# Diffusion backbone step: convolution diagonals in 32 operations, half of the convolution eviction on VectorE, two blocks' norm outputs on GpSimd

### Which function is being tuned?

```python
def layer_norm(x, g, b):
    xf = x.astype(jnp.float32)
    mu = jnp.mean(xf, -1, keepdims=True)
    var = jnp.mean(jnp.square(xf - mu), -1, keepdims=True)
    return ((xf - mu) * lax.rsqrt(var + LN_EPS)).astype(x.dtype) * g + b

def modulate(x, shift, scale):
    return x * (1 + scale) + shift

def conv_module(u, gate, conv_w, conv_b, norm_g, norm_b):
    h = u * jax.nn.sigmoid(gate)
    h = depthwise_conv(h, conv_w, width=31) + conv_b
    return jax.nn.silu(layer_norm(h, norm_g, norm_b))

def conv_pool_mixer(x, ...):
    proj = x @ w_in                      # u, gate, hp
    a = conv_module(u, gate, ...)
    b = pool_module(hp, ...)
    return jnp.concatenate([a, b], -1) @ w_out

# every sub-layer: x <- layer_norm(ALPHA * x + gate * f(modulate(x, shift, scale)))
# order: FFN (0), mixer (1), FFN (2), FFN (3), attention (4), FFN (5)
```

### What does the change do?

Each of the four operations that make diagonals, 4096 columns long, becomes eight of 512 columns, with one semaphore increment behind the eighth. For token blocks 1 and 2 the second half's convolution bank is evicted by VectorE, with a semaphore of its own. For block 0 of sub-layer 1's norm and block 2 of sub-layer 3's norm, GpSimd makes the eight `H` outputs, and ScalarE makes only `X`. VectorE's order in the mixer is rearranged so that its evictions stand between its norm operations. The core of the diff:

```diff
+POOL_INPUT = ((1, 0), (3, 2))
     def h_ready(self, sub, c, tb):
+        if (sub - 1, tb) in POOL_INPUT:
+            return self.ln_input.at((sub - 1, tb, c))
         return self.ln_out.at((sub - 1, tb, c))
...
     def dve_ln_norm(self, e, sub, tb, c):
         if c >= 3:
             e.wait_ge(*self.ln_out.at((sub, tb, c - 3)))
+            if (sub, tb) in POOL_INPUT:
+                e.wait_ge(*self.ln_input.at((sub, tb, c - 3)))
...
     def act_ln_out(self, e, sub, tb, c):
-        e.activation(out=self.H[:, c, sl], in_=t, func=AF.Identity, scale=self.FV[:, 2 * sub + 2, r, c:c + 1],
-                     bias=self.FV[:, 2 * sub + 3, r, c:c + 1])
+        if (sub, tb) not in POOL_INPUT:
+            e.activation(out=self.H[:, c, sl], in_=t, func=AF.Identity, scale=self.FV[:, 2 * sub + 2, r, c:c + 1],
+                         bias=self.FV[:, 2 * sub + 3, r, c:c + 1])
...
+    def pool_ln_input(self, e, sub, tb, c):
+        r = 1 if tb < 2 else 0
+        e.wait_ge(*self.ln_norm.at((sub, tb, c)))
+        e.tensor_scalar(out=self.H[:, c, tokens(sub, tb)], in0=self.ln_tile(sub, tb, c), scalar1=self.FV[:, 2 * sub + 2, r, c:c + 1],
+                        scalar2=self.FV[:, 2 * sub + 3, r, c:c + 1], op0=ALU.mult, op1=ALU.add).then_inc(*self.ln_input.up((sub, tb, c)))
...
     def pool_mixer(self, e):
         for i in range(4):
-            taps = self.VEC[:, CO_CW + 64 * i:CO_CW + 64 * (i + 1)]
-            e.tensor_tensor(out=self.DG[:, i, :].rearrange("p (k c) -> p k c", c=64), in0=self.IDB.unsqueeze(1).to_broadcast([128, 64, 64]),
-                            in1=taps.unsqueeze(2).to_broadcast([128, 64, 64]), op=ALU.mult).then_inc(*self.dg_done.up(i))
+            for n in range(8):
+                taps = self.VEC[:, CO_CW + 64 * i + 8 * n:CO_CW + 64 * i + 8 * n + 8]
+                o = e.tensor_tensor(out=self.DG[:, i, 512 * n:512 * n + 512].rearrange("p (k c) -> p k c", c=64),
+                                    in0=self.IDB.unsqueeze(1).to_broadcast([128, 8, 64]), in1=taps.unsqueeze(2).to_broadcast([128, 8, 64]), op=ALU.mult)
+            o.then_inc(*self.dg_done.up(i))
         e.wait_ge(*self.filled.at(('pw', 3, 2)))
         for slot in (0, 1, 2, 3, 6):
             self.pool_w13(e, 1, slot)
+        for c in range(KC):
+            self.pool_ln_input(e, 1, 0, c)
...
     def pe_conv(self, e, i, tb):
-            b[half], was = self.banks.take(('cv', i, tb, half), self.conv_out, (i, tb, half, 1))
+            if half and tb:
+                b[half], was = self.banks.take(('cv', i, tb, half), self.conv_out_v, (i, tb, 1))
+            else:
+                b[half], was = self.banks.take(('cv', i, tb, half), self.conv_out, (i, tb, half, 1))
...
+    def dve_conv(self, e, i, tb):
+        e.wait_ge(*self.filled.at(('cv', i, tb)))
+        out, src, bias = self.conv_views(i, tb, 1)
+        for r in range(2):
+            rows = slice(64 * r, 64 * r + 64)
+            e.tensor_scalar(out=out[:, :, :, r], in0=src[rows], scalar1=bias[rows], scalar2=None, op0=ALU.add).then_inc(*self.conv_out_v.up((i, tb, r)))
...
     def act_conv(self, e, i, tb):
-        for half in range(2):
+        for half in range(1 if tb else 2):
...
     def dve_mixer(self, e):
-        self.dve_ln_var(e, 'conv', 0)
-        for c in range(4):
-            self.dve_ln_norm(e, 'conv', 0, c)
+        e.wait_ge(*self.dt_done.at(3))
+        for i, tb in self.CV[1]:
+            self.dve_conv(e, i, tb)
+            if i == 0:
+                self.dve_ln_var(e, 'conv', 0)
+            else:
+                self.dve_ln_norm(e, 'conv', 0, i - 1)
+        self.dve_ln_norm(e, 'conv', 0, 3)
...
-        for n in range(5):
-            self.dve_ln_part(e, 1, 0, n, self.FIVE)
+        e.wait_ge(*self.ln_norm.at(('conv', 0, 3)))
+        e.wait_ge(*self.ln_sq.at(('conv', 0, 3)))
+        for i, tb in self.CV[2]:
+            self.dve_conv(e, i, tb)
+            self.dve_ln_part(e, 1, 0, i, self.FIVE)
+        self.dve_ln_part(e, 1, 0, 4, self.FIVE)
...
     def pool_mla(self, e):
+        for c in range(KC):
+            self.pool_ln_input(e, 3, 2, c)
```

More of the change, by code:

```diff
@@ L276, in signals @@
         self.ln_cast, self.ln_sq, self.ln_std, self.ln_out = s('ln_cast'), s('ln_sq'), s('ln_std'), s('ln_out')
+        self.ln_input = s('ln_input')
+        self.conv_out_v = s('conv_out_v')
         self.mod_a, self.sigm, self.pa_done, self.pw_scaled = s('mod_a'), s('sigm'), s('pa_done'), s('pw_scaled')
@@ L448, in act_ln_stat @@
             e.wait_ge(*was)
-        e.wait_ge(*(self.conv_out.at((c, tb, 1, 1)) if sub == 'conv' else self.resid.at((sub, c, tb))))
+        if sub == 'conv' and tb:
+            e.wait_ge(*self.conv_out_v.at((c, tb, 1)))
+        e.wait_ge(*(self.conv_out.at((c, tb, 0 if tb else 1, 1)) if sub == 'conv' else self.resid.at((sub, c, tb))))
         e.activation(out=self.XB[2 * i][:, 0:w], in_=src, func=AF.Copy).then_inc(*self.ln_cast.up((sub, tb, c)))
@@ L538, in dve_ln_norm @@
             e.wait_ge(*self.ln_out.at((sub, tb, c - 3)))
+            if (sub, tb) in POOL_INPUT:
+                e.wait_ge(*self.ln_input.at((sub, tb, c - 3)))
         elif self.ln_before:
             e.wait_ge(*self.ln_out.at(self.ln_before))
+            if self.ln_before[:2] in POOL_INPUT:
+                e.wait_ge(*self.ln_input.at(self.ln_before))
         e.tensor_tensor(out=t, in0=src, in1=self.MEAN[:, 0:w], op=ALU.subtract).then_inc(*self.ln_cent.up((sub, tb, c)))
@@ L899, in act_conv_norm, with conv_views @@
                      bias=self.vcol(CO_CNB + c)).then_inc(*self.ln_out.up(('conv', tb, c)))
+    def conv_views(self, i, tb, half):
+        return (self.CO[tb % 2][64 * half:64 * half + 64, i, :].rearrange("p (s m r) -> p s m r", s=2, r=2),
+                self.ps[self.bank[('cv', i, tb, half)]][:, 0:256].rearrange("p (s m) -> p s m", s=2), self.vcol(CO_CB + 2 * i + half))
+    def dve_conv(self, e, i, tb):
[4 more added lines that the diff above has]
+            e.tensor_scalar(out=out[:, :, :, r], in0=src[rows], scalar1=bias[rows], scalar2=None, op0=ALU.add).then_inc(*self.conv_out_v.up((i, tb, r)))
     def act_conv(self, e, i, tb):
         e.wait_ge(*self.filled.at(('cv', i, tb)))
-        for half in range(2):
-            out = self.CO[tb % 2][64 * half:64 * half + 64, i, :].rearrange("p (s m r) -> p s m r", s=2, r=2)
-            src = self.ps[self.bank[('cv', i, tb, half)]][:, 0:256].rearrange("p (s m) -> p s m", s=2)
-            bias = self.vcol(CO_CB + 2 * i + half)
+        for half in range(1 if tb else 2):
+            out, src, bias = self.conv_views(i, tb, half)
             for r in range(2):
```

### What did one profiled run look like?

The page is one execution under the profiler, slowest core; times in us unless marked ns, Lnnn a source line. Parts: engine busy times, 40 slices in busy tenths (PEclk is TensorE's granted clock), DMA queues, the critical chain, the costliest instruction groups (busy, mean ns, idle before and its releaser), DMA issues.

```text
span 2058.6 us, 31356 instructions; the slowest of 8 cores (2038.4 to 2058.6 us)
## 1 busy us (share of the span) xinstructions
PE 1915.0 (93%) x11195; PEld 933.6 (45%) x11195; DVE 875.5 (43%) x1325; ACT 805.5 (39%) x1221; POOL 358.2 (17%) x386
## 2 busy tenths in 40 slices
PE   2999999969889999999999999978999789999997
PEld 1444444425444444444444444434555434444446
DVE  1222225676356222246522214655776574222157
ACT  1222113434887111125511113566777485111135
POOL 1111025650000100136100014500000000000244
PEclk9999999989989999999999999999999999999999
DMA  9966653830213655433342320417768741422202
GB/s 181 202 117 111 108 96 62 135 56 2 52 28 56 113 103 98 91 69 57 57 82 45 57 43 1 81 34 132 139 128 137 128 90 22 82 49 43 43 37 88
DMA packets 162549, 167.52 MB, mean 81 GB/s; under 512 B 126360, under 2 KB 128860, under 8 KB 162144
## 3 DMA queue, kind: packets, MB, share of 16 engines
q0 software_dynamic: 31280, 119.22, 33.5%
q1 hardware_dynamic: 131120, 46.30, 10.9%
HBM read 245.83 MB, written 8.26 MB: 123 GB/s over the span
## 4 chain that ended last, share of the span: by engine, by line
PE 81%; ACT 7%; DMA 4%; DVE 4%; issue 3%; SPq 0%; POOL 0%; DVEq 0%; ACTq 0%; POOLq 0%
PE ps L676 44%; PE ps L690 21%; ACT big L1435 2%; PE ps L805 2%; DMA big<-w 2%; DMA big<-w_ada 1%; PE ps L847 1%; PE ps L1410 1%; DVE big L518 1%; PE ps L369 1%; PE ps L833 1%; PE ps L816 1%; PE ps L508 1%; PE ps L1123 1%; DMA big<-big 1%
## 5 line engine op out<-in xcount | busy, mean ns | idle before, releaser
L676 PE MATMUL ps<-big 128*128 128x512 bf16 x4224 | 920.3, 380 | 2.7 <-DMA big<-w 2.5
L676 PEld LDWEIGHTS ps<-big 128*128 128x128 bf16 x4224 | 412.6, 98 | 498.9 <-issue 8.9
L735 DVE TENSOR_TENSOR big<-ps,big 128x512 bf16<-128x512 f32 x264 | 182.6, 692 | 691.9 <-PE ps L676 666.8
L690 PE MATMUL ps<-big 128*128 128x512 bf16 (+1 forms) x2288 | 459.7, 363 | 0.0
L716 ACT ACTIVATE big<-ps 128x512 f32<-128x512 f32 x264 | 157.2, 597 | 681.6 <-PE ps L676 681.5
L690 PEld LDWEIGHTS ps<-big 128*128 128x128 bf16 x2288 | 222.9, 98 | 230.6
L605 DVE SCALAR_TENSOR_TENSOR big<-ps,big 128x512 f32<-128x512 f32 (+1 forms) x152 | 109.5, 722 | 255.9 <-PE ps L690 210.5
L660 POOL DMA_DIRECT2D big<-w x88 | 47.3, 544 | 874.8 <-PE ps L676 304.8
L544 DVE TENSOR_TENSOR big<-big 128x512 f32<-128x512 f32 (+1 forms) x164 | 150.2, 916 | 30.1 <-ACT big L528 14.1
L482 POOL TENSOR_TENSOR big<-big 128x512 f32<-128x512 f32 (+1 forms) x78 | 103.0, 1321 | 179.6 <-DVE big L605 179.2
L1484 DVE TENSOR_REDUCE big<-ps 128x1 f32<-128x1536 f32 x64 | 112.4, 1757 | 50.6 <-PE ps L1335 50.4
(11 more groups left out here) (136 smaller groups left out, 1407.7 us busy)
## 6 DMA issues: line engine op xcount, KB each, us to landing
big<-w POOLq DMA_DIRECT2D x88, 512.0 KB, 6.8
big<-w_ada POOLq DMA_DIRECT2D x72, 512.0 KB, 8.1
big<-w POOLq DMA_DIRECT2D x32, 704.0 KB, 6.9
big<-xT SPq DMA_DIRECT2D x6, 1024.0 KB, 15.3
yT<-big SPq DMA_DIRECT2D x16, 256.0 KB, 2.0
big<-cp_w_in POOLq DMA_DIRECT2D x6, 512.0 KB, 13.4
big<-cp_w_out POOLq DMA_DIRECT2D x4, 512.0 KB, 17.0
big<-w_o POOLq DMA_DIRECT2D x4, 512.0 KB, 8.9
```

The source lines that it names most:

```text
L676: o = e.matmul(self.ps[b[m]], lhsT=self.WJ[j % NSLOT][:, m, k, :], rhs=self.H[:, k, sl], start=k == 0, stop=k == KC - 1)
L690: o = e.matmul(self.ps[b][:, 0:w], lhsT=self.WC[c][:, j, :], rhs=self.G[:, min(tb, 2), j, t0:t0 + w], start=j == 0, stop=j == NJ - 1)
L735: e.tensor_tensor(out=self.G[:, tb, j, :], in0=self.ps[self.bank[('up', f, j, tb, 1)]], in1=self.TA[self.ta[('up', f, j, tb)]], op=ALU.mul ...
```

### What were the times without the change?

| | |
|---|---|
| time, median of 3 runs (lowest, highest) | 2058.94 us (2055.45, 2128.27) |
| profiled execution | 2060.52 us, span of its slowest core (7) 2058.6 us |
| spans of the other cores | 2038.4 to 2053.8 us |
| TensorE matmul busy on core 7 | 1915.0 us, 93% |
| VectorE, ScalarE, GpSimd busy on core 7 | 875.5, 805.5, 358.2 us |
| core 7, 400 to 540 us of the span | TensorE busy 113.01 of 140 us, granted clock 0.89 |
| core 7, 540 to 640 us | TensorE busy 84.69 of 100 us, granted clock 0.93 |
| core 7, 640 to 1340 us | TensorE busy 698.55 of 700 us, granted clock 1.00 |

### Did it help?

New time over old: 0.9972, so close to no change.

| | before | after |
|---|---|---|
| time, median of 20 runs each | 2060.67 us | 2054.72 us |
| ratio, with its 95% interval | | 0.9972 (0.9965 to 0.9979) |
| profiled execution: slowest core | 2058.6 us (core 7) | 2053.2 us (core 4) |
| profiled execution: all cores | 2038.4 to 2058.6 us | four cores 2022.3 to 2029.0 us, four 2048.9 to 2053.2 us |

What follows compares the result with a forecast made beforehand. TensorE, 93% busy, was taken to bound the kernel, so only its waits could be returned: 18 us from diagonals, 6 from convolution stages, 1 at attention's start, 25 us in sum, giving 2034 us, range 2022 to 2056.

Steps and rivals of the forecast that it cites:

- The 18 us: Diagonals in the mixer: with 32 short operations VectorE waits under 1 us at a time, TensorE's 19.3 us wait mostly goes.
- The rival: Diagonals: VectorE is not let in between operations following each other without a wait; 2066 us, no chance given.
- a milder form: Diagonals: VectorE held on some cores only, convolution gain kept; near 2053 us, no chance given.
- the convolution gain: Convolution stages: two of ScalarE's four evictions move to VectorE, eight third-block outputs to GpSimd; 6 us for both stages.
- the stronger form: Diagonals: VectorE held for all 32 operations, perhaps 10 us more, GpSimd's outputs eat the rest; 2066 us, no chance given.
- the three missed boundaries: Diagonals, slowest core before: VectorE already missed three boundaries between the four long operations; cited for the slower outcome, 2066 us.
- the start of the attention: Start of attention, second moved norm block: its outputs move from ScalarE to GpSimd, returning 1 us.

### Why was the prediction wrong?

**The main cause.** The change was forecast at 2034 us, 25 us less than before, and measured 2054.72 us against 2060.67 us: the direction is right, and a quarter of the gain came. The 18 us that were to come from the diagonals came on some cores only. On the others, here called held, VectorE was kept out for all that was left of the 32 operations: its operation with both inputs in SBUF took 27.61 us on the slowest core, against 21.97 us before, and the stretch from the projections to the convolution took 89.9 us, against 87.0 us before and 67.8 us on a quick core. In the profiled execution four cores were held, and they are the four with spans of 2048.9 to 2053.2 us; the others had 2022.3 to 2029.0 us. As each of the 18 other executions that count also had at least two cores with the long span, the slowest core never got the gain.

**The step that failed.** The prediction argued: on core 0 of the kernel before VectorE got in at the first boundary between two long operations, so the hold can be given up at a boundary, so more boundaries make the wait short. The first two parts are right for core 0. The third took for granted that a boundary is enough. It isn't: in this stream, whether VectorE gets in was settled ahead of the first operation, by whether GpSimd had to wait for something after its last DMA issue. With one operation and a wait for its completion placed there, all eight cores let VectorE in, and the changed kernel took 2028 us (ratio to the kernel before 0.9867, 0.9811 to 0.9924). With a DMA issue moved directly ahead of the diagonals, all eight were held and it took 2052.84 us on the same chip. The time of VectorE's request, the other reading of the same traces, doesn't decide: with the wait it was let in 5.45 us after the stream's start, with the DMA issue it was kept out at 2.79 us.

**The rival was named and underrated.** The prediction said that VectorE may not be let in between operations that follow each other without a wait, and that a milder form, some cores held and the convolution gain kept, ends near 2053 us. That is what happened. That the number fits within 2 us is in part luck: the milder form left out that a held core loses 2.9 us and that the attention gains 1.5 us. The sum for the stronger form doesn't come out as written (2059 and about 10 us are 2069, not 2066); measured, the hold grew by 5.6 us (27.61 - 21.97). The rival set only the upper end of the range, and the forecast went by core 0. But the slowest of eight cores sets the time, so the question was how likely it is that no core is held, and the three missed boundaries on core 7, the core that set the time, should have counted for more than core 0. The trace held the distinction, too: on core 0 the row of the diagonals has a wait of 0.93 us in its bracket, on core 7 it has none.

**Splitting makes a held core slower.** The prediction divided 28.09 us by 32 and had 0.88 us for each short operation; they took 1.00 us, 32.07 us in sum on a held core. With the split alone the stretch from the projections to the convolution took 91.1 us on the held core, against 86.5 to 87.0 us on the three held cores of the kernel before. The kernel took 2059.7 us (ratio 1.0025, 0.9995 to 1.0054, so its time doesn't settle it), set in the profiled execution by the one held core, 2057.3 us, while seven cores were at 2032.5 us or below. Once no core is held the split is worth having: with the wait added, that stretch was 66.3 to 69.8 us with 32 operations and 76.5 to 79.2 us with four, so about 10 us. The wait alone, with the four long operations, took 2046.94 us (0.9957, 0.9937 to 0.9976).

**The other terms were right.** For the convolution stages 6 us were forecast and 6.8 us measured (136.7 to 129.9 us from the first convolution matmul to the last of the output projection on the slowest cores; 136.2 to 137.2 us on all cores before, 129.7 to 131.2 us on all after). ScalarE's eviction fell from 2.02 to 0.99 us and TensorE's waits on its casts from 13.5 to 4.7 us; part of that came back as a wait on VectorE, 6.9 us in place of 2.3, where its next residual stands behind eight normalisations, five of them lengthened from 0.69 to about 1.08 us beside the GpSimd outputs. For the start of the attention 1 us was forecast and 1.5 us measured (53.8 to 52.3 us). In sum the slowest core of the profiled executions got +2.9, -6.8 and -1.5 us, -5.4 us; what lies outside these stretches cancels (the projections start 3.1 us later, and from the attention's first matmul to the end it is 3.0 us less).

**What may lie behind it.** The Trainium skill (SBUF — State Buffer, "SBUF: two separate sides") says that VectorE and GpSimd share a port pair that one of them takes for a whole instruction. The trace agrees for single operations: waits of 3.82 us and 0.82 us ended at a boundary. On a held core it doesn't: VectorE was kept out over 26 or so boundaries, 27.61 us, and there the measurement decides. The Trainium skill (GPSIMD Engine Reference, 2.1 Instruction dispatch) says that GpSimd's processors are not synchronised between consecutive instructions and that each starts the next one when its own share is done. The Trainium skill also says (Perfetto Trace Analysis, "DMA Instruction — SWDGE (GPSIMD)") that a DMA issue of GpSimd is the work of two of its processors. Together these would explain the hold: two processors that lag behind the others by the DMA issue keep some operation always under way, until a wait for completion brings all into step. No run here shows single processors, so this is an argument; shown is only that in the stream of the diagonals the wait ended the hold and the DMA issue brought it.

**What stays open.** A visible pause after the last DMA issue isn't the whole rule. Elsewhere in the kernel GpSimd adds in pairs of operations, and in each of the six traces of this case 56 of these pairs start within 0.03 us of a DMA issue's end and have VectorE ask during the first operation; VectorE got in between the two operations every time. At 8 other such pairs it was kept out for both, 2.92 to 2.95 us. In the 56 GpSimd had waited ahead of the issue, and the VectorE result that the pair waits for came 0.22 to 0.26 us before the issue's end; in the 8 it hadn't, and the result was there before the issue began. Neither difference explains the diagonals: with the DMA issue moved directly ahead of them GpSimd had waited 0.74 to 1.93 us ahead of the issue and all cores were held, and on a held core of the changed kernel the last result that the diagonals wait for came 0.2 us before the issue's end. How long a pause is needed isn't known either; 0.14 us was enough on a core of the kernel with the split alone. The added operation and the wait for it weren't tested apart, but a held stream begins with the same operation, without the wait, so the operation alone is unlikely to be the cure.

### What carries over to other kernels?

Before cutting a GpSimd stream into short operations to let VectorE in, look at what stands directly ahead of it: behind a DMA issue with no real wait, the whole stream can act as one operation, as it did here on the held cores, and the cut only makes it longer. One small operation and a wait for its completion ahead of the stream cost 1.2 us of GpSimd and decided 25 us here. In a kernel whose time is that of the slowest of several cores, read the suspected wait on every core; a behaviour that differs from core to core counts with its worst core.

### What was not expected of the hardware?

- A VectorE operation with both inputs in SBUF can be kept waiting over many GpSimd operations: 27.61 us over operations of 1.00 us each. A VectorE operation that reads PSUM ran beside the same stream in 0.68 us.
- A DMA issue of GpSimd can have an effect on the compute operations that follow it: the same 32 operations took 32.04 us with VectorE held behind a DMA issue and 39.69 us with VectorE let in behind a wait.
- The granted clock of TensorE between 400 and 460 us, as a share of 2.4 GHz, was 0.80 on the held core of the changed kernel and 0.97 with the wait added, with waits of TensorE of 24.9 us and of 2.5 us at most in that stretch. The rows of the windows (us, then busy us of PE, PEld, DVE, ACT, POOL, clock, DMA share, GB/s), core 4 of after and core 0 of the kernel with the wait:

```profile
400.00:460.00 60.00, 33.46 (x174) 15.23 (x176) 43.83 (x34) 18.83 (x26) 41.60 (x44) 0.80 0.53 93
```

```profile
400.00:460.00 60.00, 56.98 (x281) 25.72 (x285) 35.11 (x57) 31.01 (x44) 44.64 (x39) 0.97 0.39 66
```
